# A fused attention and DeltaNet block on eight cores: 64-wide products of the block inverse sent in turn to both halves of PSUM, and column sums of squares as two rounded passes in five heads

### Which function is being tuned?

```python
def forgetting_attention(q, k, v, f_logit, b_f, qn_g, kn_g):
    kh = rmsnorm(to_heads(k, FOX_HEADS), kn_g)      # sum of squares over the head's 128 dimensions
    ...
    p = jax.nn.softmax(logits, axis=-1)

def chunk_gated_delta_rule(q, k, v, g, beta):
    ...
    M = jnp.where(strict, jnp.einsum('bhncd,bhnsd->bhncs', kb, k) * decay, 0.0)
    A = M + jnp.eye(CHUNK, dtype=jnp.float32)
    rhs = jnp.concatenate([vb, kb * jnp.exp(gc)[..., None]], axis=-1)
    sol = lax.linalg.triangular_solve(A, rhs, left_side=True, lower=True, unit_diagonal=True)
```

### Which lines change?

The products of the steps INV0 + 1 to INV0 + 3 are issued in pairs: one of a pair writes partitions 0 to 63 of its bank, the other partitions 64 to 127 of another bank, and the signals to VectorE come after the last product of each kind, at the end of the step. VectorE's copies read the upper partitions where the products now lie there. In heads 2 to 6 the squares of the keys are split: ScalarE writes the rounded squares `sq_hi` (at the place of `g_nt`), VectorE the full squares to `vT` and then the remainder `sq_lo` (at the place of `vT`), and TensorE sums both, in float32r, into the same banks. Heads 0, 1 and 7 keep the plain sums. Beyond the diff shown, a new semaphore `fox_sq_hi` is declared, and in the norm of x at the beginning one semaphore is merged into another, with its counts.

```diff
--- before.py
+++ after.py
@@ -135,6 +135,13 @@
         q_raw = sb("q_raw", [P, P + HALO], F32, main)
         main.close()
 
+        squares = ExitStack()
+        sb("squares_pad", [P, 2 * (W_END + OWN_RING * HALF) + 2 * SEQ], F32, squares)
+        sq_lo = sb("sq_lo", [P, SEQ], F32R, squares)
+        sb("squares_pad_lo", [P, 3 * SEQ], F32, squares)
+        sq_hi = sb("sq_hi", [P, SEQ], F32R, squares)
+        squares.close()
+
         tail = ExitStack()
         WO_PLACES, HI_PLACES = 16, 12
         wo_raw = sb("wo_raw", [P, WO_PLACES, 2 * HALF], F32, tail)
@@ -425,6 +432,11 @@
                 return 3
             return (1, 3, 2)[(s - SCAN0) % 3]
 
+        SPLIT_SQUARES = range(2, H - 1)
+
+        def squares_done(m):
+            return sum(2 if k in SPLIT_SQUARES else 1 for k in range(m + 1))
+
         def k_late(m):
             return (21, 6)[m] if m < 2 else 0
 
@@ -728,10 +740,15 @@
         def _(pe):
             pe.wait_ge(consts, 6)
 
-            def column_sums(to, sq, start=True, stop=True):
+            def column_sums(to, m):
 
                 for g in range(2):
-                    mm = pe.matmul(to[g], ones[:, :], half(sq, g), start=start, stop=stop)
+                    if m not in SPLIT_SQUARES:
+                        mm = pe.matmul(to[g], ones[:, :], half(f_s(m), g), start=True, stop=True)
+                    else:
+                        for n, sq in enumerate((sq_hi, sq_lo)):
+                            mm = pe.matmul(to[g], ones[:, :].bitcast(F32R), half(sq[:, :], g), start=(n == 0),
+                                           stop=(n == 1))
                 return mm
 
             pe.wait_ge(small_in, 80)
@@ -868,27 +885,28 @@
                     pe.wait_ge(gdn_t1, 4 * m + 4)
                     pe.wait_ge(inv_p_out, P_OUT * m + 2)
                     for j in range(NB):
-                        mm = pe.matmul(half_blk(mC, j)[TOP, :], pair_products(m)[:, j, :], pair_inverses(m)[:, j, :],
-                                       start=True, stop=True)
-                    mm.then_inc(inv_t, 1)
-                    for j in range(NB):
-                        mm = pe.matmul(half_blk(mB, j)[TOP, :], pair_inverses(m)[:, j, :], pair_products(m)[:, j, :],
-                                       start=True, stop=True)
-                    mm.then_inc(inv_u, 1)
+                        t = pe.matmul(half_blk(mC, j)[LOW, :], pair_products(m)[:, j, :], pair_inverses(m)[:, j, :],
+                                      start=True, stop=True)
+                        u = pe.matmul(half_blk(mB, j)[TOP, :], pair_inverses(m)[:, j, :], pair_products(m)[:, j, :],
+                                      start=True, stop=True)
+                    t.then_inc(inv_t, 1)
+                    u.then_inc(inv_u, 1)
                 if s == INV0 + 2:
                     pe.wait_ge(inv_u_out, U_OUT * m + 2)
-                    for g in range(2):
-                        for j in range(4):
-                            mm = pe.matmul(half_blk((mA, mB)[g], j)[TOP, :], blk(g_n, 4 * g + j)[:, TOP],
-                                           side(blk(g_u[:, :], 4 * g + j), 6, 1), start=True, stop=True)
+                    for j in range(4):
+                        last = [pe.matmul(half_blk((mA, mB)[g], j)[(TOP, LOW)[g], :], blk(g_n, 4 * g + j)[:, TOP],
+                                          side(blk(g_u[:, :], 4 * g + j), 6, 1), start=True, stop=True)
+                                for g in range(2)]
+                    for mm in last:
                         mm.then_inc(inv_p, 1)
                 if s == INV0 + 3:
                     pe.wait_ge(inv_t_out, m + 1)
-                    for g in range(2):
-                        pe.wait_ge(inv_p_out, P_OUT * m + g + 3)
-                        for j in range(4 * g, 4 * g + 4):
-                            mm = pe.matmul(half_blk((mA, mB)[g], j % 4)[TOP, :], blk(tri(m), j)[TOP, TOP],
-                                           side(blk(g_nt[TOP, :], j), 6, 1), start=True, stop=True)
+                    pe.wait_ge(inv_p_out, P_OUT * m + 4)
+                    for j in range(4):
+                        last = [pe.matmul(half_blk((mA, mB)[g], j)[(TOP, LOW)[g], :], blk(tri(m), 4 * g + j)[TOP, TOP],
+                                          side(blk(g_nt[TOP, :], 4 * g + j), 6, 1), start=True, stop=True)
+                                for g in range(2)]
+                    for mm in last:
                         mm.then_inc(inv_u, 1)
                 for j in range(NB):
                     at = scan_step(j)
@@ -919,9 +937,11 @@
 
             def fox(m, slot):
                 if slot == 28 + k_late(m):
-                    pe.wait_ge(fox_sq, m + 1)
+                    pe.wait_ge(fox_sq, squares_done(m))
+                    if m in SPLIT_SQUARES:
+                        pe.wait_ge(fox_sq_hi, m - SPLIT_SQUARES.start + 1)
                     pe.wait_ge(inv_u_out, U_OUT * (m + 1))
-                    column_sums((mB, mC), f_s(m)).then_inc(fox_ss, 1)
+                    column_sums((mB, mC), m).then_inc(fox_ss, 1)
                 if slot == GATE_ROW and m in GATE_HEADS:
                     pe.wait_ge(gate_added, KT * m)
                     pe.wait_ge(fox_done, m + 1)
@@ -1253,6 +1273,10 @@
                     act.wait_ge(q_sq, 2 * m + 1)
                     act.activation(qsq, gq, ACT.Square).then_inc(q_sq, 1)
                     log_exp_tables()
+                if slot == 27 and m in SPLIT_SQUARES:
+                    act.wait_ge(fox_taken, 2 * m + 1)
+                    act.wait_ge(inv_u, U_DONE * (m + 1))
+                    act.activation(sq_hi[:, :], fk[:, :], ACT.Square).then_inc(fox_sq_hi, 1)
                 if slot == 29 + k_late(m):
                     act.wait_ge(fox_ss, m + 1)
                     act.activation(f_s(m), mBC, ACT.Ln, bias=eps[:, :], scale=1.0 / HD).then_inc(fox_norm, 1)
@@ -1645,9 +1669,9 @@
                         dve.tensor_copy(blocks(tri(m)[to, :])[:, :, to], pairs(mA[rows, :])[:, :, at])\
                             .then_inc(inv_p_out, 1)
                 if s == INV0 + 1:
-                    first, second = slice(0, BASE), slice(BASE, 2 * BASE)
+                    first, second, third = slice(0, BASE), slice(BASE, 2 * BASE), slice(2 * BASE, 3 * BASE)
                     dve.wait_ge(inv_t, m + 1)
-                    dve.tensor_copy(blocks(tri(m)[second, :])[:, :, first], pairs(mC[first, :])[:, :, first])\
+                    dve.tensor_copy(blocks(tri(m)[second, :])[:, :, first], pairs(mC[third, :])[:, :, first])\
                         .then_inc(inv_t_out, 1)
                     dve.wait_ge(inv_u, U_DONE * m + 1)
                     dve.tensor_copy(blocks(g_u[first, :])[:, :, second], pairs(mB[first, :])[:, :, first])\
@@ -1657,12 +1681,12 @@
                 if s == INV0 + 2:
                     for g in range(2):
                         dve.wait_ge(inv_p, 3 * m + g + 2)
-                        dve.tensor_copy(sides(half(g_nt[TOP, :], g), 6, 1), compact((mA, mB)[g], 6, TOP))\
+                        dve.tensor_copy(sides(half(g_nt[TOP, :], g), 6, 1), compact((mA, mB)[g], 6, (TOP, LOW)[g]))\
                             .then_inc(inv_p_out, 1)
                 if s == INV0 + 3:
                     for g in range(2):
                         dve.wait_ge(inv_u, U_DONE * m + g + 2)
-                        dve.tensor_copy(sides(half(g_u[TOP, :], g), 6, 1), compact((mA, mB)[g], 6, TOP))\
+                        dve.tensor_copy(sides(half(g_u[TOP, :], g), 6, 1), compact((mA, mB)[g], 6, (TOP, LOW)[g]))\
                             .then_inc(inv_u_out, 1)
                 for j in range(NB):
                     at = scan_step(j)
@@ -1707,7 +1731,14 @@
                 if slot == 27 + k_late(m):
                     dve.wait_ge(fox_taken, 2 * m + 1)
                     dve.wait_ge(inv_u, U_DONE * (m + 1))
-                    dve.tensor_tensor(f_s(m), fk[:, :], fk[:, :], ALU.mult).then_inc(fox_sq, 1)
+                    if m in SPLIT_SQUARES:
+                        dve.tensor_tensor(vT[:, :], fk[:, :], fk[:, :], ALU.mult).then_inc(fox_sq, 1)
+                        dve.wait_ge(fox_sq, squares_done(m) - 1)
+                        dve.wait_ge(fox_sq_hi, m - SPLIT_SQUARES.start + 1)
+                        dve.tensor_tensor(sq_lo[:, :], vT[:, :], sq_hi[:, :].bitcast(F32), ALU.subtract)\
+                            .then_inc(fox_sq, 1)
+                    else:
+                        dve.tensor_tensor(f_s(m), fk[:, :], fk[:, :], ALU.mult).then_inc(fox_sq, 1)
                 if slot == 30 + k_late(m):
                     dve.wait_ge(fox_norm, 2 * m + 2)
                     dve.tensor_tensor(fk[:, :], fk[:, :], f_s(m), ALU.mult).then_inc(fox_k, 1)
```

More of the change, by code:

```diff
@@ L204, in hybrid_block @@
         c_spread = sem("c_spread")
-        x_squared = sem("x_squared")
         x_norm = sem("x_norm")
@@ L286, in hybrid_block @@
         fox_sq = sem("fox_sq")
+        fox_sq_hi = sem("fox_sq_hi")
```

(8 more changed lines are left out.)

### What does the profiler show before the change?

One profiled execution on the slowest core, in us unless ns is written; L12 is line 12 of the kernel. 1 busy time (PEld: TensorE's weight loads), 2 busy tenths in 40 slices (PEclk: granted clock), 3 DMA queues, 4 the chain that ended last, 5 costly groups with the idle time before them and its releaser, 6 DMA issues.

```text
span 1177.0 us, 16243 instructions; the slowest of 8 cores (1172.3 to 1177.0 us)
## 1 busy us (share of the span) xinstructions
PE 1121.8 (95%) x5974; PEld 920.9 (78%) x5974; DVE 762.1 (65%) x1979; ACT 487.2 (41%) x825; POOL 335.6 (29%) x277
## 2 busy tenths in 40 slices
PE   6799899999999999999999999999999999999796
PEld 5676578888877888788878887888888888888574
DVE  3598878857966855588375936595238623783657
ACT  6755465234333433243333324333425232434645
POOL 0000046114411254124522453136312541245000
PEclk9899999999999999999999999999999999999798
DMA  8999934121533245313642345133112321147991
GB/s 264 325 331 333 319 84 118 36 81 37 167 117 93 61 152 147 97 57 109 161 111 51 105 147 152 54 91 115 56 53 63 120 87 45 45 109 184 276 292 61
DMA packets 59744, 156.09 MB, mean 133 GB/s; under 512 B 7161, under 2 KB 7161, under 8 KB 54161
## 3 DMA queue, kind: packets, MB, share of 16 engines
q1 hardware_dynamic: 59666, 155.07, 43.8%
HBM read 153.92 MB, written 1.12 MB: 132 GB/s over the span
## 4 chain that ended last, share of the span: by engine, by line
PE 71%; DVE 13%; DMA 8%; ACT 4%; issue 2%; SPq 1%; POOL 0%; DVEq 0%; ACTq 0%
PE ps L760 47%; PE ps L824 5%; DMA ada<-in_w_mod 3%; DMA x_rows<-in_x_all 3%; DVE ada L1377 3%; PE ps L984 2%; PE ps L948 1%; PE ps L963 1%; DVE mixed L1604 1%; PE ps L905 1%; DMA mixed<-in_w_gate 1%; PE ps L820 1%; PE ps L908 1%; PE ps L851 1%; DVE lo_hi L1391 1%
## 5 line engine op out<-in xcount | busy, mean ns | idle before, releaser
L760 PE MATMUL ps<-lo_hi 128*128 128x512 f32 (+1 forms) x3168 | 800.5, 400 | 18.9 <-DVE lo_hi L1391 14.1
L760 PEld LDWEIGHTS ps<-lo_hi 128*128 128x128 f32 (+1 forms) x3168 | 570.2, 186 | 152.9 <-issue 34.5
L693 POOL TENSOR_TENSOR lo_hi<-raw,lo_hi 128x512 fp32r<-128x512 f32 x116 | 153.3, 1322 | 457.5 <-ACT lo_hi L1090 457.4
L698 POOL TENSOR_TENSOR lo_hi<-raw,lo_hi 128x512 fp32r<-128x512 f32 x123 | 161.7, 1325 | 296.7 <-ACT lo_hi L1100 296.4
L1100 ACT ACTIVATE lo_hi<-raw 128x512 fp32r<-128x512 f32 x128 | 79.6, 629 | 145.1 <-DMA raw<-in_w_own 144.6
L1203 ACT ACTIVATE small<-ps 128x128 f32<-128x128 f32 x64 | 17.7, 277 | 195.5 <-PE ps L905 195.4
L1090 ACT ACTIVATE lo_hi<-raw 128x512 fp32r<-128x512 f32 x116 | 72.3, 624 | 60.4 <-DMA raw<-in_w_main 60.3
L824 PE MATMUL ps<-lo_hi 128*128 128x384 f32 x384 | 94.4, 354 | 0.0
L1377 DVE SCALAR_TENSOR_TENSOR ada<-ada,c_all 128x2048 f32<-128x2048 f32 x32 | 73.1, 2287 | 21.4 <-DMA ada<-in_w_mod 21.3
L1604 DVE TENSOR_TENSOR small<-g_nt,small 128x24 f32<-128x24 f32 (+28 forms) x406 | 84.9, 247 | 1.0
L1610 DVE TENSOR_TENSOR small<-small 128x24 f32<-128x24 f32 (+28 forms) x406 | 76.2, 225 | 1.0
(11 more groups left out here) (274 smaller groups left out, 1411.0 us busy)
## 6 DMA issues: line engine op xcount, KB each, us to landing
ada<-in_w_mod SPq DMA_DIRECT2D x32, 1024.0 KB, 18.1
raw<-in_w_own SPq DMA_DIRECT2D x128, 256.0 KB, 2.9
raw<-in_w_main SPq DMA_DIRECT2D x116, 256.0 KB, 3.0
mixed<-in_w_gate SPq DMA_DIRECT2D x64, 256.0 KB, 3.0
wo_raw<-in_w_out SPq DMA_DIRECT2D x32, 512.0 KB, 12.1
x_rows<-in_x_all SPq DMA_DIRECT2D x8, 1024.0 KB, 20.7
rows_bc<-rows_scratch SPq DMA_DIRECT2D x15, 512.0 KB, 5.8
raw<-in_w_begin SPq DMA_DIRECT2D x8, 408.0 KB, 18.2
```

The lines of the kernel that those rows point to most:

```text
L693: pool.tensor_tensor(wr_lo[:, i % W_RING, :, :], w_raw[:, i % W_RING, :, :], wr_hi[:, i % W_RING, :, :].bitcast(F32), ALU.subtract).then_i ...
L698: pool.tensor_tensor(own_lo[:, own_place(o), :], own_raw[:, own_place(o), :], own_hi[:, own_place(o), :].bitcast(F32), ALU.subtract).then_ ...
L760: mm = pe.matmul(half(to, g), w, half(h[:, kt, :], g), start=(kt == 0 and n == 0), stop=(kt == KT - 1 and n == 2))
```

### How fast was the old version?

| | |
|---|---|
| time, median of 3 runs | 1180.17 us (1177.62 to 1180.72) |
| profiled execution: its time, its span | 1178.78 us, 1177.0 us (slowest core 7) |
| TensorE matmul busy | 1121.8 us, 95% |
| TensorE weight load busy | 920.9 us, 78% |
| VectorE, ScalarE, GpSimd busy | 762.1, 487.2, 335.6 us (65%, 41%, 29%) |
| chain that ended last | TensorE 71%, VectorE 13%, DMA 8%, ScalarE 4% |
| mean granted TensorE clock, core 7 | 0.987 |
| column sums (L734) | 32 passes, 592 ns each from start to end |
| 64-wide products (L871, L875, L882, L890) | 128 passes each, 218 to 225 ns from start to end |

### What was predicted before the run?

The prediction took TensorE alone to set the pace in the middle heads. From 1180.2 us it took 4.3 us for the column sums and 8 us for the block products, giving 1168 us, with a range of 1160 to 1177 us.

### Did it help?

The kernel now needs 1.4% less time.

The changed kernel takes 1163.87 us (median) against 1180.17 us before, 16.3 us less; the ratio is 0.9859, 95% interval 0.9831 to 0.9886, which is 13.5 to 19.9 us less.

A forecast was written before the change was run, and what follows sets the result against it.

The forecast's parts named there:

- the column sums: Column sums of the squares on TensorE: four rounded passes replace four slow ones, 1.7 us becomes 0.85 us, 4.3 us over five heads.
- the term of the products: 64-column block products sent in turn to both PSUM halves may run side by side: about 8 us less over eight heads.
- TensorE sets the pace: Middle heads: TensorE is busy 95% of the span, so what leaves its queue comes off the end nearly whole.
- The copies that start together after both products: Three copies after both products, about 1.3 us, stay hidden because 2.3 us of projection stand before the next products.
- half of their bound: Block products: halving their 30 us exactly gives 15 us; about 8 us taken, since loads and issue may set part of 58 ns.
- no wait: Before the column sums: 2.8 us are free for ScalarE's square and one more VectorE pass of about 1.23 us.
- The strongest way to the other side: Passes stay 58 ns apart and TensorE waits 0.5 us a head: 1180 us; within 0.3% given 0.15, slower 0.04.

### Why was the prediction right, and where it was off?

The prediction was 1168 us with a range of 1160 to 1177 us, 12 us less than before: 4.3 us by the column sums and 8 us by the products. The kernel took 1163.87 us, 16.3 us less. The direction, the range and the mechanism of the products held; the step that said that nothing would wait for the longer chain of squares did not. The two terms were off in opposite directions, so the sum lay nearer to the measured time than the term of the products did, and that part is luck.

**The main cause is that two 64-wide products that write different halves of PSUM's partitions, sent one after the other, run on TensorE at the same time.** In the timeline of the changed kernel the passes of a pair start at most 10 ns apart, and a pair follows every 58 ns, where one pass took 58 ns before. With the products changed alone a head was 1.8 us shorter and the eight cores' mean span 13.4 us shorter, of 15.6 us by the whole change on a later visit. With the same order, banks and signals but every product in one half, the first 32 passes of a head took 2.00 us again instead of 1.08, and a head took 123.8 us, as with the column sums changed alone: all of this gain was gone. The Trainium skill, TensorEngine Tiling (Array Packing), Key Properties, says that different tiles can load weights and multiply in parallel; the trace agrees, at 10 ns or less between the starts of two.

**TensorE sets the pace, so what leaves its queue leaves the span: right.** Its matmul busy time fell by 18.1 us, the slowest span in these two traces by 17.3 us. The copies that start together after both products stayed hidden: in head 5 three copies ended at 817.40 us, the next products began at 818.32 us. Behind the last group of products, though, the late signal moved VectorE's squares back, as told below.

**The products were taken at half of their bound: the step that was mis-sized.** The bound was one half of 30 us, 15 us, from 16 passes in 0.93 us. I took 8, because weight loads or issue might set part of the 58 ns. Nothing of that is seen here: 16 passes in pairs take 0.61 to 0.62 us up to the next load of the projection where they took 1.08 us, 0.46 to 0.47 us saved of at most 0.47 (eight passes of 58 ns). The measured 1.8 us a head would be 14.4 us over eight heads, and the mean of the cores fell by 13.4 us. From head 0 to head 1 only 0.7 us of the 1.8 shows with the products changed alone; what else bounds TensorE there was not looked into.

**The column sums were taken at 4.3 us: too much, because the step "no wait" failed.** The pace is right where nothing else stands in the way: 0.23 us a pass for 0.42, four passes, 0.8 us a head in heads 5 and 6. But in heads 2 to 4 the whole change is only 0.2 us a head shorter than the products alone. The prediction had 2.8 us free between square and sums and put ScalarE's pass and one VectorE pass of 1.23 us into it. Two things were missing. That VectorE pass takes 2.21 us when a GpSimd subtraction is under way. And with the signal at the end of the last group of products, both of VectorE's copies and so its squares start later against TensorE: in head 5 its first square begins 1.00 us after the projection goes on behind the products (821.90 to 822.90 us), where it was 0.55 us (829.83 to 830.38), and the sums start 3.53 us after that square's start (822.90 to 826.43) and not 4.04 us (830.38 to 834.42). So in head 5 the 2.21 us just fit, with 0.05 us between VectorE's end and the first load of the sums. In heads 2 to 4 VectorE has a piece of the gate of 0.74 us ahead of its squares, and TensorE waits: idle for 0.48 us at the first load of the sums in 21 of the 24 cases on the eight cores, and for 1.0 to 1.3 us in the other three, all in head 2. With VectorE's first pass left out these heads became 0.3 to 0.7 us shorter in the mean of the cores and heads 5 and 6 did not change, so the wait for VectorE is shown; that it is the gate piece that sets heads 2 to 4 apart is read from the timeline, and no run took it out. The squares so gave 0.8 us twice and 0.2 us three times, 2.2 us in all. With the squares changed alone a head was 0.7 to 1.0 us shorter: there the signals come as in the kernel before, and TensorE was idle for only 0.05 us at the sums of heads 2 to 4.

**The strongest way to the other side had two parts, and one of them happened.** It was that the passes stay 58 ns apart, and that TensorE waits 0.5 us a head for the longer chain of squares or copies, for 1180 us. The passes did not stay apart; had they done so, the time would be about what the kernel with every product in one half showed, 1173.08 us, ratio 0.9981 (0.9966 to 0.9996). The wait for the squares did come in heads 2 to 4, with 0.48 us.

What stays open: with the squares changed alone the time of the slowest core did not fall (0.9997, 0.9981 to 1.0014) though the mean of the cores fell by 3.2 us. The slowest core lay 5.5 us above the mean instead of 3.0; it was core 7 in four of the eight executions and another core in each of the others. Whether that is the draw of 8 executions or something of this kernel is not shown. Nor did any run take out the merged semaphore at the beginning alone; all the kernels compared here but the one before have it.

### What carries over to other kernels?

Small products of at most 64 output rows are worth sending in turn to partitions 0 to 63 and 64 to 127 of PSUM, in neighbouring places of the queue: here 64 passes a head gave up 1.8 us of their 4.2. Going to the other half only after all of the first gave 0.5 us of that. When work is moved to VectorE with two SBUF inputs, look at what GpSimd does in those microseconds before the pass is priced by its size, and for a gain below one per cent on eight cores read a repeated stretch or the mean of the cores, since here the slowest of eight hid a gain of 3 us.

### What did the runs show of the hardware?

**VectorE and GpSimd take turns.** In the changed kernel's trace the pass of 128x1024 elements with two SBUF inputs ran 40 times on the eight cores: 37 times it began during a GpSimd subtraction and took 2.20 to 2.21 us, ending about 1.08 us after GpSimd's, and 3 times no GpSimd operation was under way when it began and it took 1.22 to 1.23 us. With the column sums changed alone it began about 10 ns before GpSimd's in heads 5 and 6: all 16 times it took 1.22 to 1.23 us and GpSimd's operation, usually 1.3 us, took 2.36 to 2.37. In the kernel without VectorE's first pass it was the first to begin in heads 2 to 6, took 1.21 to 1.23 us, and GpSimd's took 1.92 to 2.24. So whichever begins first runs at its own length, and the other waits for it to end. The Trainium skill, SBUF — State Buffer, SBUF: two separate sides, says that a VectorE operation with two SBUF inputs and a GpSimd operation that reads SBUF take a shared pair of ports as an exclusive lock: the first to start has it for the whole instruction, and the other blocks. The traces agree, at 1.0 us more for the pass that came second.

**TensorE's starts are not always in the order of the program.** With all products of one half ahead of all of the other, passes of the later line started at 818.00 and 818.11 us and passes of the earlier line at 818.06, 818.12 and 818.17 us. I had expected either next to none of this overlap, since passes would start in their order, or all of it; 0.5 us a head of the 1.8 came.
